# Two 32-byte pads ahead of the activation tiles taken out, and a 64x1 scratch column moved

**Profile.** The page is one execution under the profiler, slowest core; times in us unless marked ns, Lnnn a source line. Parts: engine busy times, 40 slices in busy tenths (PEclk is TensorE's granted clock), DMA queues, the critical chain, the costliest instruction groups (busy, mean ns, idle before and its releaser), DMA issues.

```text
span 3807.5 us, 45943 instructions
## 1 busy us (share of the span) xinstructions
PE 3524.9 (93%) x18417; PEld 2895.9 (76%) x18417; DVE 2190.0 (58%) x2898; ACT 1529.1 (40%) x1900; POOL 734.2 (19%) x334
## 2 busy tenths in 40 slices
PE   6999999999899899999998789999769699999996
PEld 4566677677687688888886567777547699999996
DVE  3343446545366555545325444545654899999996
ACT  3344442334222221121124433333342677777774
POOL 2111111122123222222223111111011222222210
PEclk9999999999999999999999999999889899999998
DMA  3111113143553144444311113132532899999996
GB/s 126 40 50 56 56 61 123 56 149 125 188 189 127 45 138 142 151 150 149 97 39 49 58 68 135 63 117 92 155 114 80 335 378 378 380 384 382 377 378 244
DMA packets 127268, 611.68 MB, mean 161 GB/s; under 512 B 14353, under 2 KB 15769, under 8 KB 102226
## 3 DMA queue, kind: packets, MB, share of 16 engines
q1 hardware_dynamic: 122306, 591.44, 42.4%
q0 software_dynamic: 4608, 16.78, 1.7%
q10 hardware_dynamic: 144, 0.52, 0.0%
HBM read 525.39 MB, written 83.27 MB: 160 GB/s over the span
## 4 chain that ended last, share of the span: by engine, by line
PE 81%; DVE 9%; ACT 4%; DMA 3%; issue 2%; POOL 1%; SPq 0%; DVEq 0%; ACTq 0%; POOLq 0%
PE bank L264 17%; PE bank L266 17%; PE bank L265 17%; PE bank L3085 4%; PE bank L3087 4%; PE bank L3086 4%; PE bank L3097 2%; PE bank L3095 2%; PE bank L3096 2%; PE bank L616 2%; PE bank L585 1%; PE bank L594 1%; PE bank L605 1%; DVE stg L1619 1%; DVE res L854 1%
## 5 line engine op out<-in xcount | busy, mean ns | idle before, releaser
L264 PE MATMUL bank<-XH,WH 128*128 128x512 f32 (+1 forms) x2696 | 1085.2, 403 | 97.1 <-DVE XL L2018 16.2
L266 PE MATMUL bank<-XH,WL 128*128 128x512 f32 (+1 forms) x2696 | 1055.4, 391 | 0.0
L265 PE MATMUL bank<-XL,WH 128*128 128x512 f32 (+1 forms) x2696 | 1053.5, 391 | 0.0
L252 POOL TENSOR_TENSOR WL<-WR,WH 128x1024 fp32r<-128x1024 f32 (+1 forms) x249 | 494.3, 1985 | 2161.1 <-ACT WH L244 2161.1
L264 PEld LDWEIGHTS bank<-XH,WH 128*128 128x128 f32 x2696 | 512.1, 190 | 267.0 <-issue 76.8
L265 PEld LDWEIGHTS bank<-XL,WH 128*128 128x128 f32 x2696 | 513.5, 190 | 108.8 <-issue 6.3
L266 PEld LDWEIGHTS bank<-XH,WL 128*128 128x128 f32 x2696 | 512.9, 190 | 105.7
L244 ACT ACTIVATE WH<-WR 128x1024 fp32r<-128x1024 f32 (+1 forms) x249 | 216.5, 870 | 612.6 <-PE bank L266 592.0
L3026 DVE TENSOR_TENSOR EL<-ER,EH 128x2816 fp32r<-128x2816 f32 x120 | 369.1, 3082 | 4.0 <-POOL warm L3269 4.0
L3021 ACT ACTIVATE EH<-ER 128x2816 fp32r<-128x2816 f32 x120 | 306.5, 2563 | 151.7 <-PE bank L3087 89.0
L3085 PE MATMUL bank<-EH,WH 128*128 128x352 f32 x1024 | 335.6, 328 | 1.5 <-DVE WL L3187 1.5
(11 more groups left out here) (511 smaller groups left out, 5009.0 us busy)
## 6 DMA issues: line engine op xcount, KB each, us to landing
ER<-in_wu_dram SPq DMA_DIRECT2D x48, 1408.0 KB, 9.1
ER<-in_wd_dram SPq DMA_DIRECT2D x40, 1408.0 KB, 9.6
aq<-in_w_ada_dram SPq DMA_DIRECT2D x96, 512.0 KB, 3.9
WR<-in_w_in_dram SPq DMA_DIRECT2D x89, 512.0 KB, 4.5
ER<-in_wg_dram SPq DMA_DIRECT2D x32, 1408.0 KB, 8.1
res<-in_wg_dram SPq DMA_DIRECT2D x16, 1408.0 KB, 8.5
res<-in_wu_dram SPq DMA_DIRECT2D x16, 1408.0 KB, 8.6
WR<-in_wg_dram SPq DMA_DIRECT2D x16, 1408.0 KB, 8.3
```

Source lines behind the costliest of these rows:

```text
L252: e.tensor_tensor(WL[:, n % 2 * 1024:n % 2 * 1024 + m], raw, hi.bitcast(F32), ALU.subtract).then_inc(*w_lo.up("w_lo", n))
L264: e.matmul(bank[bk][:, 0:b - a], whi, xhi, start=k == 0, stop=False)
L265: e.matmul(bank[bk][:, 0:b - a], whi, xlo, start=False, stop=False)
L266: mm = e.matmul(bank[bk][:, 0:b - a], wlo, xhi, start=False, stop=k == K - 1)
```

**Timings so far.**

| | before |
|---|---|
| median of 3 runs | 3805.49 us (3805.28 to 3809.31) |
| profiled execution, its own time | 3809.31 us |
| its span in the profile | 3807.5 us |
| mean granted TensorE clock | 0.971 of full speed |
| TensorE matmul busy | 3524.9 us (93%), 18417 instructions |
| TensorE weight load busy | 2895.9 us (76%) |
| VectorE busy | 2190.0 us (58%) |
| ScalarE busy | 1529.1 us (40%) |
| GpSimd busy | 734.2 us (19%) |
| DMA share of the 16 engines, hardware queue q1 | 42.4% |

**Computes.**

```python
def first_block(x, p, positions, ...):
    h = rmsnorm(x, g_mix);  u = h @ w_in                      # 60 column tiles of 128
    y_a, y_b = mla_mixer(...), pool_mixer(...)
    y_c, y_d = ssd_mixer(z, xbc, dt, ..., a_log, ...), rglru_mixer(...)
    x = x + (sum of gates[i] * (y_i @ w_branch[i])) @ w_out
    x = x + jnp.square(jax.nn.relu(rmsnorm(x, g_mlp) @ w_ff1)) @ w_ff2
    x = x + (p @ w_ple) * jax.nn.sigmoid(rmsnorm(x, g_ple) @ w_ple_gate)
    return rmsnorm(x, g_final)

def ssd_mixer(...):
    dt = jax.nn.softplus(dt + dt_bias)
    a_head = -jnp.exp(a_log)
    a = dt * a_head                                           # then a cumulative sum
    ...

def second_block(x, ...):
    x_out = gated linear attention and retention of h @ w_in_2, then @ w_out_2
    x = x + mod * x_out
    x = x + mod * expert_choice_ffn(h2, w_router, w_gate, w_up, w_down)   # 16 experts, 128 tokens each
    return _rmsnorm(x, final_norm_w)
```

**Change tried.** Two unnamed tensors of 8 float32 columns (32 bytes in each partition) are no longer allocated: one ahead of XH and XL, one ahead of XH3 and XL3. All that is allocated behind the first one in its scope (XH, XL, cqv, the tiles of attention, of the state-space stage and of the recurrence that don't fit in res, yr, gr, mrg, FH, FL, PH, PL, pT) begins 32 bytes lower, and so do XH3, XL3 and h2. The tensors par, con, WH, WL, WR, stg, res and aq2 lie ahead of the pads and stay; XH2, XL2, EH and ER are allocated in scopes without a pad and stay. The 64x1 value alog, exp(a_log), is written to a new 513th column of dtw in place of column 30 of mst. No instruction, shape, order or wait differs in the source.

```diff
@@ program
     cs_ = sb("cs_", 24)
     cf = sb("cf", 16)
-    sb("XH_pad", 8, c=c1)
     XH, XL = sb("XH", 8 * T, F32R, c1), sb("XL", 8 * T, F32R, c1)
...
     qk, mst = R("qk", 4 * T), R("st", 32)
-    dtw = R("dtw", 512)
+    dtw = R("dtw", 513)
     c.close()
...
     dt64, dte, acs64, end64 = (dtw[0:64, i * 128:i * 128 + n] for i, n in enumerate((128, 128, 128, 64)))
-    alog, acs_t, sel_t = mst[0:64, 30:31], acq, ac2
+    alog, acs_t, sel_t = dtw[0:64, 512:513], acq, ac2
...
     er = sb("ER", 2 * 2816, c=c1)
-    sb("XH3_pad", 8, c=c2)
     XH3, XL3 = sb("XH3", 8 * T, F32R, c2), sb("XL3", 8 * T, F32R, c2)
```

**Effect.** Slower: a run takes 0.79% more time than it did.

The changed kernel took 3839.98 us (median of 6 runs, 3833.22 to 3842.5) against 3807.34 us before (6 runs, 3805.28 to 3809.31): ratio 1.0079, 95% interval 1.0067 to 1.0089, slower by 32.6 us between these medians. Over all 15 runs on record of the changed kernel the median is 3836.59 us, 29.3 us slower. The profiled execution took 3831.74 us with a span of 3829.9 us; the mean granted clock was 0.973 of full speed (0.971 before), so the clock isn't where the time went.

What follows compares the result with a forecast made beforehand. The prediction took TensorE to bound the kernel nearly everywhere. With no instruction or wait changed, and the moved addresses and alog taken as free, its terms summed to 0 us: 3805 us, range 3788 to 3830 us.

Steps and rivals of the forecast that it cites:

- TensorE bounds the kernel: Nearly everywhere: TensorE holds 81% of the chain of waits, mostly split products with 512-column matmuls on XH, 396 to 408 ns each.
- Moving alog, the 64x1 scratch column, is free: alog moves by an address only; its one reader takes 273 ns, once, and the move can't be worth more.
- EH, the experts' moving operand, already stands at the position that XH gets and costs no more: Position within 64 bytes: 256-column matmuls take 281 ns on EH, 284 on XH2, so the address was put at 0 us.
- ScalarE's split of EH and of XH shows no cost of the address either: ScalarE: 2563 ns for 2816 columns of EH, 1047 for 1024 of XH; 0.85 ns a column beyond a fixed part.
- The rival that the new position costs TensorE, 3829 us: Matmuls on XH and FH cost 3 ns more each, 24 us in all; chance of slower by over 0.2%: 0.28.

**Why the prediction missed.**

The prediction said 3805 us, no change, with a range up to 3830; the kernel took 3839.98 us.

**The main cause.** Below, distance is the address of a matmul's moving operand minus that of its weights, modulo 256 bytes, and an interval is the time from one matmul's start to the next one's. A split matmul (one of the three that make a float32 product) of 512 columns starts every 228.9 ns at distance 64 and every 233.3 ns at distance 32 (the stage on FH before and after). Taking the pads away turned XH, XL, FH, FL, XH3 and XL3 from 64 to 32 while WH and WL stayed. That is 7872 matmuls (2112 x 3 on XH and XH3, 512 x 3 on FH), and 7872 x 4.4 ns = 34.6 us if every one of them is back to back with the next, against 32.6 us measured (29.3 us over all 15 runs of the changed kernel). Moving the weights alone 32 bytes down, with every activation tile left at its new address, brought the pace back to 228.9 ns and the time to 3813.7 us (ratio 1.0012 to the kernel before); of the 5.8 us left, 5.4 are the 1392 matmuls on XH2, which this put at distance 96, from 229.6 to 233.5 ns each. Moving weights and activation tiles up together, which gave XH its old address but not its old distance, left 233.3 ns on FH and 3834.5 us. TensorE alone, with no other engine at work, gave 229.0 and 233.2 to 233.4 ns at the two distances, but for one block at distance 64 that took 233.3; in a second such run all eight places tried, that block's addresses among them, gave 228.9 to 229.0 and 233.3 to 233.4.

**TensorE bounds the kernel: right.** It holds 81% of the chain of waits before and after, and in a stage like the feed-forward products it is never idle, so a longer step goes straight into the time: 140 us of them held 613 matmuls before and 601 after.

**Moving alog, the 64x1 scratch column, is free: right.** With alog put back and the pads still out, the kernel took 3836.4 us, as slow as the changed kernel.

**EH, the experts' moving operand, already stands at the position that XH gets and costs no more, so the address is free and the sum is 0 us: the step that failed, three times over.** The address cost 4.4 ns on each of the moved matmuls. First, this step took the position within 64 bytes as what could matter; what counts is the distance to the weights, and EH is read against other weights, HH, at distance 0. Second, it compared at 256 columns, where the distances rank otherwise: measured by themselves, distances 64 and 32 both take 117.8 ns and 0 takes 119.9, while at 512 columns they take 229.0, 233.2 and 226.8. Third, it compared mean durations, 281 ns on EH against 284 on XH2, and these don't measure throughput. The start-to-start times in the same trace are 118.6 ns on EH and 116.2 on XH2, with the sign turned round: a difference of 2% in pace, at distances 0 and 64, stood in the trace of before and the durations hid it.

**ScalarE's split of EH and of XH shows no cost of the address either: it could not show one.** Two durations (2563 ns for 2816 columns, 1047 for 1024) always fit a rate and a fixed part, so they bound nothing. And the cost is TensorE's own.

**The rival that the new position costs TensorE, 3829 us: right in where, off in how much and why.** It priced 7872 matmuls at 3 ns, borrowed from that difference of durations; they cost 4.4 ns each, and the range, which ended at 3830, had no room for that. The rival put the cost down to reads meeting other engines' writes, and the blocks with TensorE alone show the cost with no other engine at work. The chance of slower was 0.28 and should have been larger: thousands of back-to-back matmuls that all change in the same way turn each nanosecond into 8 us, and no row bounded that nanosecond.

**What the trace can't show.** That a load of the next weights runs beside each matmul is in the trace (a load begins at each matmul's start, 190 ns of a step of 229 to 233), and the dependence on the distance of the two fits two streams read at once that get in each other's way. No counter shows a stalled read, so this mechanism is argued, not shown; no run used a loaded weight tile for a second matmul either, which would tell whether the load has a part in it. The Trainium skill says in "TensorE: Matmul & The Clock Gate", section "Step-by-step: what each phase is for", that the engine has two separate read ports for SBUF and that loading the next weights takes no read bandwidth from the running matmul. By that rule the distance would make no difference; the runs have 226.8, 229.0 and 233.3 ns for the same instructions at three distances, and the measurement decides for this data type and pattern. The same page, section "Wait — 56ns, not 53.3ns?", gives 215.7 ns start to start for 512 columns at the full clock; the best distance measured here took 226.8 ns, each matmul with a weight load of its own.

**What to carry to other kernels.**

When a change moves tiles that TensorE streams back to back, read the start-to-start step in a window without idle time (length over count, or the start times themselves), not the mean duration, and compare it by the distance between moving operand and weights, at the same number of columns. A pad that looks idle may set that distance for thousands of matmuls; give it a name or an assertion on the two addresses, and look again whenever anything between the two tiles changes size. Here every nanosecond of the step is worth 8 us of 3807.

**What the runs showed of the hardware.**

- With TensorE alone at the full clock, float32r matmuls of 512 columns, each with its own weight load of 128 by 128, start every 226.8 ns at distance 0, 229.0 at 64, 231.6 at 16, 232.4 at 128, 233.2 to 233.3 at 32, 48, 96 and 192, and 234.2 at 160; the pattern repeats after 256 bytes in the four distances tried twice.
- At 256 columns distance 0 is the worst of three: 119.9 ns against 117.8 at 32 and 64.
- At distance 64 the three steps of a split product differ regularly, about 226, 229 and 232 ns; at 32 they are 233 each. Which of the three operands gets the 226 changes from run to run at the same addresses (high by high in the stage on FH of the kernel before, low by high with the pad ahead of XH put back), while the mean stays at 228.9.
- One block at distance 64 ran at 233.3 ns, and at 228.9 at the same addresses in another run.
